# Layer 0 of a two-layer decoder step: projections by channel block, step sizes in column groups, another order of the small work, and y stored by tile

**Trace summary.** One profiled execution on the slowest core, in us unless ns is written; L12 is line 12 of the kernel. 1 busy time (PEld: TensorE's weight loads), 2 busy tenths in 40 slices (PEclk: granted clock), 3 DMA queues, 4 the chain that ended last, 5 costly groups with the idle time before them and its releaser, 6 DMA issues.

```text
span 1717.6 us, 21740 instructions
## 1 busy us (share of the span) xinstructions
PE 1599.1 (93%) x8044; PEld 1247.0 (73%) x8044; DVE 1207.8 (70%) x1544; ACT 839.1 (49%) x878; POOL 134.1 (8%) x216
## 2 busy tenths in 40 slices
PE   5999999699999899858989999999999999999994
PEld 4765655499999756634678888788888888888883
DVE  1598553544444359984478888888878889788882
ACT  2014440233333231363357776767677676776761
POOL 3001110100000001544300000000000000000000
PEclk9999699899999999979979999999999999999997
DMA  9330313655551422561539999999999999999991
GB/s 294 136 115 9 98 62 121 199 168 173 172 172 59 148 72 79 141 175 56 185 116 342 389 362 314 341 315 386 320 323 367 325 389 316 322 342 358 369 321 35
DMA packets 174471, 385.85 MB, mean 225 GB/s; under 512 B 29574, under 2 KB 78855, under 8 KB 174234
## 3 DMA queue, kind: packets, MB, share of 16 engines
q1 hardware_dynamic: 166674, 367.78, 61.1%
q0 software_dynamic: 7696, 16.69, 3.6%
HBM read 377.55 MB, written 7.19 MB: 224 GB/s over the span
## 4 chain that ended last, share of the span: by engine, by line
PE 83%; DVE 5%; SPq 5%; ACT 3%; issue 2%; DMA 1%; POOL 1%; POOLq 0%; DVEq 0%; ACTq 0%
PE psum L1394 77%; SPq L736 3%; PE psum L2138 1%; DVE parts L2927 1%; ACT arena L948 1%; DMA arena<-state_conv_b 1%; DVE arena L2971 1%; SPq L731 1%; SPq L733 1%; PE psum L1557 1%; PE psum L1595 0%; PE psum L1402 0%; PE psum L1603 0%; PE psum L1899 0%; ACT zone L1241 0%
## 5 line engine op out<-in xcount | busy, mean ns | idle before, releaser
L1394 PE MATMUL psum<-parts 128*128 128x512 f32 (+2 forms) x5076 | 1033.8, 365 | 21.6 <-DVE parts L2524 8.3
L1394 PEld LDWEIGHTS psum<-parts 128*128 128x128 f32 x5076 | 868.4, 188 | 175.6 <-issue 16.5
L2927 DVE TENSOR_TENSOR parts<-arena,parts 128x2048 fp32r<-128x2048 f32 (+1 forms) x280 | 604.0, 2168 | 107.8 <-ACT parts L1320 106.9
L1320 ACT ACTIVATE parts<-arena 128x2048 fp32r<-128x2048 f32 (+1 forms) x280 | 509.7, 1822 | 219.9 <-PE psum L1394 212.7
L1394 PE MATMUL psum<-arena 128*128 128x320 f32 (+13 forms) x1312 | 293.0, 407 | 9.9 <-DVE zone L2722 5.0
L1394 PEld LDWEIGHTS psum<-arena 128*128 128x128 f32 (+3 forms) x1312 | 185.9, 179 | 110.7 <-issue 55.8
L1394 PE MATMUL psum<-arena,zone 128*128 128x512 f32 (+6 forms) x438 | 116.2, 530 | 4.1 <-ACT arena L948 1.4
L1119 ACT ACTIVATE parts<-arena 128x1024 fp32r<-128x1024 f32 x66 | 67.4, 1057 | 98.8 <-PE psum L1394 98.8
L948 ACT ACTIVATE arena<-psum 128x512 f32<-128x512 f32 (+6 forms) x108 | 58.8, 590 | 78.1 <-PE psum L2001 20.9
L2524 DVE TENSOR_TENSOR parts<-arena,parts 128x1024 fp32r<-128x1024 f32 x66 | 78.6, 1223 | 22.2 <-ACT parts L1119 22.2
L1394 PEld LDWEIGHTS psum<-arena,zone 128*128 128x128 f32 (+3 forms) x438 | 55.1, 184 | 52.9 <-issue 47.8
(11 more groups left out here) (393 smaller groups left out, 915.0 us busy)
## 6 DMA issues: line engine op xcount, KB each, us to landing
arena<-o_we_down SPq DMA_DIRECT2D x88, 1024.0 KB, 5.6
arena<-o_we_gate SPq DMA_DIRECT2D x64, 1024.0 KB, 6.4
arena<-o_we_up SPq DMA_DIRECT2D x64, 1024.0 KB, 6.1
arena<-o_we_gate SPq DMA_DIRECT2D x32, 768.0 KB, 4.3
arena<-o_we_up SPq DMA_DIRECT2D x32, 768.0 KB, 4.3
arena<-e_w_in SPq DMA_DIRECT2D x7, 2048.0 KB, 20.8
arena<-e_w_gate SPq DMA_DIRECT2D x11, 1024.0 KB, 5.4
arena<-e_w_up SPq DMA_DIRECT2D x11, 1024.0 KB, 7.9
```

The lines of the kernel that those rows point to most:

```text
L1320: act.activation(hi_piece(i, words), raw_piece(i, words), ACT.Copy).then_inc(behind("piece_hi"), 1)
L1394: return pe.matmul(dst, w, m, start=start, stop=stop)
L2927: dve.tensor_tensor(lo_piece(i, words), raw_piece(i, words), hi_piece(i, words).bitcast(F32), ALU.subtract).then_inc(behind("piece_lo"), 1)
```

**Timings so far.**

| what | value |
|---|---|
| median of 3 runs (lowest to highest) | 1717.14 us (1715.22 to 1718.95) |
| the profiled execution: its own time, its span | 1719.24 us, 1717.6 us |
| busy share of the span: PE, DVE, ACT, POOL | 93%, 70%, 49%, 8% |
| PE busy in 40 to 160 us | 120 of 120 us |
| DVE busy in 20 to 60 us; in 60 to 140 us | 4.92 of 40 us; 76.16 of 80 us |
| granted PE clock in 100-120, 120-140, 140-160, 160-180, 180-200 us | 0.97, 0.85, 1.00, 0.91, 0.60 |
| z group 0 (starts at 120.19 us), z group 1 (130.81 us) | 9.90 us, 7.03 us |
| first instruction of the scan's exponents on PE | 183.80 us |

**Computes.**

```
h = rms_norm(x) * gain                                  # 320 tokens x 1024
val, gate, z, xbc, dt = split(h @ e_w_in)               # 512, 512, 1024, 1536, 16 columns
u  = val * sigmoid(gate)
ya = silu(layer_norm(causal_conv(u, 31 taps)))          # 512 channels
xbc = silu(causal_conv(xbc, 4 taps))                    # 1536 channels
dt = softplus(dt + dt_bias)                             # 16 heads
y  = rms_norm((ssm_scan(xbc, dt) + skip) * silu(z))
x  = x + [ya, y] @ e_w_out                              # then the FFN, then layer 1
y_prompt, y_sample = x                                  # at the very end
```

**Patch.**

- Value and gate are computed by channel block (value 0, gate 0, value 1, ...) in place of all values and then all gates. VectorE gates block 0 and starts its convolution; it gates the other blocks in the middle of the convolutions.
- dt is computed transposed (16 heads by 320 tokens), with the eight terms of the contraction in four groups of 32 PSUM partitions, two terms in each; ScalarE evicts it, and three small matmuls against stacked unit matrices add the four groups and turn them by token tile.
- The two halves of z for the 64 sample tokens go to the two halves of the partitions of one bank, in alternating matmuls (five groups in place of six).
- The mean moves directly behind dtT; the running sums and the variance move ahead of the prompt's xbc tail and z group 2; centring, steps and the sums move to earlier or later channels of VectorE's second convolution; ScalarE's order follows.
- y is stored by SyncE, one tile at a time, each when its two halves have been added; GpSimd's overflow loop no longer waits for the last addition.

```diff
         @block.sync
             while_overflow(sp, overflow)
+            sp.wait_ge(sem("overflow_added"), 1)
+            for i, t0, n in TILES:
+                sp.wait_ge(sem("back_added"), 6 * NE - 4 + 2 * i)
+                sp.dma_start(out["y_prompt"][0, t0:t0 + n, :] if i < 2 else out["y_sample"].rearrange("b t d -> (b t) d"),
+                             x[0:n, i, :]).then_inc(sem("y_stored"), 16)
+            sp.wait_ge(sem("y_stored"), 48)
         @block.gpsimd
-            pool.wait_ge(sem("back_added"), 6 * NE)
             while_overflow(pool, lambda w: pool.wait_ge(sem("back_added"), w * 6 + 6 * NE + 6))
-            load(out["y_prompt"][0].rearrange("(a p) d -> p a d", p=P), x[:, 0:2, :], "y_stored")
-            load(out["y_sample"].rearrange("b t d -> (b t) d"), x[0:64, 2, :], "y_stored")
-            pool.wait_ge(sem("y_stored"), 32)
+            pool.sem_inc(sem("overflow_added"), 1)
         @block.scalar
-            act.wait_ge(*reached("dt_mm"))
-            for i, t0, n in TILES:
-                copy(raw_dt[0:n, i, :], bank(4)[0:n, 16 * i:16 * i + 16], "dt_raw_ready")
+            act.wait_ge(*reached("dtT_mm"))
+            act.activation(dtT[0:112], bank(4)[0:112, 0:T], ACT.Copy).then_inc(*reaches("dtT_taken"))
...
+            act.wait_ge(*reached("dt_mm"))
+            for i, t0, n in TILES:
+                copy(raw_dt[0:n, i, :], bank(2)[0:n, 16 * i:16 * i + 16], "dt_raw_ready")
             act.wait_ge(*reached("dt_abs_ready"))
             own.link(act.activation(dt_log, dt_abs, ACT.Exp, scale=-1.0))
             act.activation(dt_log, dt_log, ACT.Ln, bias=1.0).then_inc(*reaches("dt_log_ready"))
-            z_silu(3)
-            xbc_silu(range(4))
-            z_silu(4)
+            z_silu(0)
...
         @block.tensor
-            for n, signal in ((0, "val_mm"), (1, "gate_mm")):
-                arrived(n)
-                for c in range(CA):
+            for c in range(CA):
+                for n, signal in ((0, "val_mm"), (1, "gate_mm")):
+                    if c == 0:
+                        arrived(n)
                     for k in range(KD):
                         ins = mm(bank(4 * n + c)[:, 0:T], piece(n)[:, k, c * P:(c + 1) * P], hT[:, k, :], k == 0, k == KD - 1)
                     ins.then_inc(sem(signal), 1)
...
+            for k in range(KD):
+                r0 = 32 * (k % 4)
+                ins = mm(bank(4)[r0:r0 + NH, 0:T], w_dt[:, k, :], hT[:, k, :], k < 4, k >= 4)
+            ins.then_inc(*reaches("dtT_mm"))
+            pe.wait_ge(sem("xbc_ready"), XC)
+            pe.wait_ge(sem("ua_ready"), CA)
+            for c in range(CA):
+                ins = mm(bank(3)[:, 0:T], ones, ua[:, c, :], c == 0, c == CA - 1)
+            ins.then_inc(*reaches("mean_mm"))
+            pe.wait_ge(*reached("dtT_taken"))
             for i, t0, n in TILES:
-                for k in range(KD):
-                    ins = mm(bank(4)[0:n, 16 * i:16 * i + 16], hT[:, k, t0:t0 + n], w_dt[:, k, :], k == 0, k == KD - 1)
+                ins = mm(bank(2)[0:n, 16 * i:16 * i + 16], dtT[0:112, t0:t0 + n], head_parts[0:112, :, 0].bitcast(F32), True, True)
             ins.then_inc(*reaches("dt_mm"))
...
                 for k in range(KD):
-                    ins = mm(bank(5 + g % 3)[0:n, :], hT[:, k, t0:t0 + n], piece(5 + h)[:, k, :], k == 0, k == KD - 1)
+                    for u in ((0, 1) if i == 2 else (h,)):
+                        r0 = NS * u if i == 2 else 0
+                        ins = mm(bank(5 + g % 3)[r0:r0 + n, :], hT[:, k, t0:t0 + n], piece(5 + u)[:, k, :], k == 0, k == KD - 1)
                 ins.then_inc(sem("z_mm"), 1)
...
-            z_group(2)
-            pe.wait_ge(sem("tails_ready"), 5)
-            (the prompt's xbc tail)
-            pe.wait_ge(sem("ua_ready"), CA)
-            (the mean)
-            z_group(3)
-            z_group(4)
             pe.wait_ge(*reached("dA_ready"))
             pe.wait_ge(*reached("ua_centred"))
             (the running sums)
-            pe.wait_ge(sem("xbcT_ready"), 4)
-            pe.wait_ge(sem("tails_ready"), 8)
-            token_major(0)
             pe.wait_ge(*reached("squares_ready"))
             (the variance)
-            z_group(5)
+            pe.wait_ge(sem("tails_ready"), 5)
+            (the prompt's xbc tail)
+            z_group(2)
+            z_group(3)
+            pe.wait_ge(sem("xbcT_ready"), 4)
+            pe.wait_ge(sem("tails_ready"), 8)
+            token_major(0)
+            z_group(4)
             pe.wait_ge(sem("xbcT_ready"), 8)
             token_major(1)
         @block.vector
             for c in range(CA):
                 own.wait()
-                conv(*tokens(ua, c), u_p[:, c, :], u_s[:, c], vecA[:, c, :], vecA[:, c, 31:32], WA, "ua_ready")
+                dve.wait_ge(sem("u_ready"), c + 1)
+                conv(*tokens(ua, c), u_p[:, c, :], u_s[:, c], vecA[:, c, :], vecA[:, c, 31:32], WA, "ua_ready",
+                     {0: {16: 1, 30: 2}, 1: {16: 3}}.get(c))
...
-            within = {3: steps, 4: centre, 9: variance, 10: running_sums, 11: diagonal}
+            within = {2: [centre, biased_steps], 4: [steps], 10: [variance, running_sums], 11: [diagonal]}
```

More of the change, by code:

```diff
@@ L116, in constants @@
     put("half", np.full((P, 3), -0.5))
-    rows = np.zeros((3 * NH, NH, P), np.float32)
-    rows[:NH] = rows[2 * NH:] = np.repeat(np.eye(NH, dtype=np.float32)[:, :, None], P, 2)
+    rows = np.zeros((P, NH, P), np.float32)
+    for first in range(0, P, 2 * NH):
+        rows[first:first + NH] = np.repeat(np.eye(NH, dtype=np.float32)[:, :, None], P, 2)
     put("head_row", rows)
@@ L331, in step_program @@
         c_pad = at(SPARE + 3 * D, NG, NB, NS)
+        dtT = at(TMP + CA * T, T)
         raw_dt = new(3, NH)
@@ L618, in step_program @@
         ONCE = {
-            "vector": ["dt_abs_ready", "dA_ready", "ua_centred", "var_ready", "cum_taken", "diag_ready", "r_taken", "c_pad_ready", "ua_normed",
+            "vector": ["ua_centred", "dt_abs_ready", "dA_ready", "var_ready", "cum_taken", "diag_ready", "r_taken", "c_pad_ready", "ua_normed",
                        "x_lo_ready", "tok_cleared", "ki_centred", "wsT_ready", "q_packed", "sc_p_taken", "work_s_ready",
@@ L622, in step_program @@
                        ],
-            "scalar": ["last_ready", "neg_a_ready", "dt_log_ready", "squares_ready", "decs_ready", "x_hi_ready", "halo1_ready", "ki_squared", "ws_ready", "qk_squared",
+            "scalar": ["dtT_taken", "last_ready", "neg_a_ready", "dt_log_ready", "squares_ready", "decs_ready", "x_hi_ready", "halo1_ready", "ki_squared", "ws_ready", "qk_squared",
                        "e_gap_ready"],
             "pool": ["ua_rstd_ready", "x_skip0_ready", "x_skip1_ready", "x_skip2_ready"],
-            "tensor": ["paramsT_mm", "dt_mm", "tails_u_mm", "tails_xs_mm", "tails_xp_mm", "mean_mm", "cum_mm", "var_mm", "rstd_mm", "dA_sum_mm", "inter_mm",
+            "tensor": ["paramsT_mm", "dtT_mm", "mean_mm", "dt_mm", "tails_u_mm", "tails_xs_mm", "cum_mm", "var_mm", "tails_xp_mm", "rstd_mm", "dA_sum_mm", "inter_mm",
                        "stateT1_mm",
@@ L660, in step_program @@
                   [("e_w_out", k, n, 512 * h, 512) for h in range(2) for k, n in ((0, 8), (8, 4))]
-        used0 = [("val_mm", 4), ("gate_mm", 4), ("xbc_mm", 4), ("xbc_mm", 8), ("xbc_mm", 12), ("z_mm", 6), ("z_mm", 6),
+        used0 = [("val_mm", 4), ("gate_mm", 4), ("xbc_mm", 4), ("xbc_mm", 8), ("xbc_mm", 12), ("z_mm", 5), ("z_mm", 5),
                  ("mix_out_mm", 1), ("mix_out_mm", 4), ("mix_out_mm", 5), ("mix_out_mm", 8)]
@@ L697, in _ @@
                 load_state(b)
-            sp.wait_ge(sem("z_mm"), 6)
+            sp.wait_ge(sem("z_mm"), 5)
             load_piece0(10)
@@ L963, in _ @@
                          bank(6 + h)[:, 120 * c:120 * c + 120].rearrange("p (b t) -> p b t", b=4), "halo_ready")
-            act.activation(head_parts[0:48], head_row[0:48], ACT.Copy)
+            act.activation(head_parts, head_row, ACT.Copy)
             for c in range(CA):
@@ L985, in z_silu @@
                 n = TILES[i][2]
-                act.wait_ge(sem("z_mm"), g + 1)
-                act.activation(z[0:n, i, 512 * h:512 * h + 512], bank(5 + g % 3)[0:n, :],
+                if g < 5:
+                    act.wait_ge(sem("z_mm"), g + 1)
+                r0 = NS * h if i == 2 else 0
+                act.activation(z[0:n, i, 512 * h:512 * h + 512], bank(6 if i == 2 else 5 + g % 3)[r0:r0 + n, :],
                                ACT.Silu).then_inc(sem("z_ready"), 1)
@@ L1005, in token_major @@
                         copy(b_tok[0:n, i, :], src[0:n, 0:256], "x_tok_ready")
[L1007 to L1018, removed]
             act.wait_ge(sem("rows_in"), 16 * 10)
@@ L1024, in _ @@
             act.activation(dt_log, dt_log, ACT.Ln, bias=1.0).then_inc(*reaches("dt_log_ready"))
-            z_silu(3)
-            xbc_silu(range(4))
-            z_silu(4)
+            z_silu(0)
+            act.wait_ge(*reached("tails_u_mm"))
```

(69 more changed lines are left out.)

**Effect.** Faster: a run takes 1.3% less time than it did.

The kernel after took 1693.53 us, the median of four runs (1692.38 to 1697.12), against 1717.45 for the kernel before: a ratio of 0.9865, 95% interval 0.9847 to 0.9884. The profiled execution took 1693.63 us, with a span of 1692.0.

The account below looks back on a forecast made before the run. TensorE was taken to bound the kernel through layer 0, and a serial GpSimd tail to set the end. About 11.5 us from layer 0 and 7 from the end made 18.5 us saved: 1698.6 us, between 1691 and 1707.

Parts of the forecast that it names:

- the wrong term: End of the program: y_sample, stored by SyncE right behind its addition, lands near 1701.3 us, not 1708.3: 7 us saved.
- 3.4 for dt: Layer 0, TensorE: dt matmuls of 5.20 us become four overlapping groups of about 1.2 plus small matmuls of about 0.5.
- some 7 for the samples' z: Layer 0, TensorE: the sample's two z groups take 7 to 8.6 us in place of about 15.
- 2 for the clock of z group 0: Layer 0, TensorE: z group 0 took 9.90 us against 7.03 at a lower granted clock; 2 us come back.
- less 1: Layer 0, TensorE: about 1 us lost again behind the sums that now stand together.
- That column groups overlap: Layer 0, TensorE: seen in carried products, two 64-column matmuls of 512 take 1.08 us, two full ones 1.76.
- the early convolutions make the mean free: Layer 0: four convolutions end about 114 us, TensorE asks at about 116; no added wait, VectorE leads by 25 us.
- The late gate piece: Layer 0 rival: gate stalls interleaved blocks, column groups don't overlap, mean waits on VectorE: about 1723 us; slower given 0.03.

**Why the time fell, and where the prediction was right and wrong.**

**The main cause is the end of the program: 15.4 of the 25.6 us between the two traces.** Before, GpSimd stored y and waited for it, and the span ended 19.43 us after the last addition; after, it ends 4.01 us after. With the new end alone (SyncE stores y by tile and waits), and layer 0 untouched, it is 4.2 us, and the kernel took 1705.27 us against 1716.89. By these times alone the end is worth 11.6 us, 7.6 to 14.9 by the interval, or about half of the whole; that it is the larger part rests on the traces. Of the 15.4 us, 3.7 are the earlier issue (GpSimd's overflow loop and the first of its two issues lay between the addition and the store of y_sample), 3.1 the shorter landing (3.3 us where it took 6.4), and 8.6 the closing: 9.3 us from the landing to the end before, 0.7 after.

**The closing was the wrong term.** The prediction took the end to move with the landing of y_sample, from 1708.3 to about 1701.3 us, and counted 7 us; it left the 9.3 us behind the landing as they were. They belonged to GpSimd. When SyncE stored y but GpSimd waited for it, the span ended 9.1 us after the landing; when GpSimd stored and SyncE waited, it ended 9.2 us after GpSimd's last issue, with the data landed in between. With GpSimd out of it the span ended 0.4 to 0.8 us after the landing, in four kernels. What GpSimd does in those 9 us stays open: no row of the trace shows it. The other two parts of the end were sized right: 6.8 us measured, 7 predicted. The 7 us took a landing of some 3 us behind SyncE's issue, for which the prediction had no row; in five kernels it took 3.2 to 3.7.

**Layer 0: the saving was sized about right, but it did not all arrive in the profiled run.** The prediction counted 11.5 us: 3.4 for dt, some 7 for the samples' z, 2 for the clock of z group 0, less 1. dt fell from 5.20 to 2.00 us (1.27 and 0.73), the two z groups became one of 7.09, and z group 0 went from 9.90 to 7.13 us. The lower clock came later instead, at 0.83 in 140 to 150 us: z groups 2 and 3 took 15.24 us together, where two z groups had taken 14.04, about the 1 us counted as lost. Between the first dt matmul and the first exponent the traces show 68.74 and 55.66 us, a saving of 13.1. Ahead of that stretch the profiled run lost 3.6 us, of which 2.26 were a wait for the gate's weights, and behind it 1.6.

**That column groups overlap was right.** With all dt terms on the same 16 partitions and both z halves on the same 64, dtT took 4.50 us for 1.27 and the samples' z 13.95 for 7.09. The Trainium skill, TensorE: Matmul & The Clock Gate, section on packing small matmuls, gives 2.38 times for three column tiles of 32. Four gave 3.5 times here (4.50 over 1.27), and two of 64 gave 2.0 (13.95 over 7.09), so the traces agree in kind.

**The order lets the column groups pay in their own stage, but the whole shows little of it.** The prediction said that the early convolutions make the mean free and keep VectorE ahead; they did, with the last of the four long convolutions done at 116.9 us and the mean's matmuls running on from 119.86. What it did not say is that the column groups need this lead: with the groups and the new end in the old order, TensorE waited 6.07 us for VectorE. From the first dt matmul to the first exponent it took 61.73 us there, 65.31 in the new order without column groups, 67.15 to 68.74 with neither, and 55.59 to 57.21 with both. Counted on to the output projection it took 123.9, 126.4, 132.9 to 134.7, and 118.3 to 123.2, so there the groups in the old order come within 0.7 to 5.6 us of both together: behind the wait the scan took 62.2 us, and in three of the four kernels with both (the kernel after and three that differ from it in the end alone) it took 66.4 to 67.6, at a lower clock. To that mark the groups save 9 to 11 us by themselves, the order 6 to 8, and both together 10 to 16 (10 to 13 in three of the four kernels), so the two do not simply add. Each of these is one execution, and how the wait and the clock behind it hang together was not tested. The times alone do not separate the groups from the whole: the groups with the new end in the old order came to a ratio of 0.988 (0.9857 to 0.9903), the whole change to 0.9865 (0.9847 to 0.9884).

**The late gate piece was named as a risk, and it is a matter of the run.** The profiled run waited 2.26 us for it. In the four other traces with value and gate interleaved the value, gate and xbc blocks took 86.6 us up to the first dt matmul, against 86.5 before, so the interleaving cost nothing there.

**What the clock takes back differs from run to run.** The scan behind the stretch took 61.1 us in one run and 66.4 to 67.6 in three others with the same layer 0, at a mean granted clock of 0.80 and of 0.72 to 0.74; between 180 and 200 us the kernel after ran at 0.50, the lower level of 1.2 GHz. That is more than several of the prediction's terms. With the new order but no overlap of column groups, the stretch alone would give about 1703 us; the profiled run took 1693.76, with 6.5 us of the difference in the scan and 2.9 us ahead of the stretch. That kernel's runs reached from 1693.76 to 1702.25 us (median 1696.85), and whether the clock made that spread too is not shown.

The sum: 18.5 us were predicted (1698.6 us), and the medians show 23.9 (1693.53 us). In the traces it is 25.6: 15.4 at the end, where 7 were counted, and 10.2 ahead of it, where 11.5 were counted. Most of the 2.3 us that the profiled run saved between the output projection and the last addition is the clock in layer 1: two groups of 32 small matmuls took 3.59 and 3.68 us before, at a granted clock of 0.53 and 0.50, and 1.98 and 1.99 us after, at the full clock, while a later group took 5.17 us and not 3.65. Why the clock was granted otherwise there was not tested.

**What to carry to other kernels.**

Measure the end of a program from the last piece of work, and ask of each part of it whose it is: here the closing of the engine that waited for the landing took 9.3 us and the landing itself 6.4, so the last store and the last wait go to an engine that closes fast, and GpSimd is let go early. Equal small matmuls in different column groups cost little more here than one of them (two groups 7.09 us for 13.95), but taking work off the bounding engine pays in its stage only as far as the next engine has a lead; count that lead before the gain, and read on past the next stage before calling it a gain of the whole. And where a stretch runs at a clock that differs between executions, compare stages between marks in the traces, since the time alone hides several microseconds.

**What the runs showed of the hardware that was not expected.**

- About 9 us (9.1 to 9.4 in four kernels) pass between GpSimd's last instruction on the output and the end of the span, whether it was a wait or an issue; where GpSimd was done early and SyncE waited for the landing, it is 0.4 to 0.8 us behind the landing.
- Stored in the same three parts, y_sample landed 3.8 us after GpSimd's issue and 3.2 to 3.7 us after SyncE's: the queue itself makes little difference. The 6.4 us of before were those of a store right behind one of 1,024 KB.
- The same 302 matmuls of the scan took 56.27 or 62.77 us in kernels with the same instructions there, at a mean granted clock of 0.80 or 0.72; busy time times clock is 45.0 and 45.2, so the clock accounts for the difference.
